# An expert mixture in four 32-column strips of TensorE, with float32 weights straight from an 18-chunk ring

**Profiler page.** How to read it: one execution, slowest core, us unless ns; L and a number is a source line. 1 busy time by engine, 2 the same in 40 slices (tenths; PEclk the granted TensorE clock), 3 DMA queues, 4 the chain that set the end, 5 groups by cost and what they waited for, 6 DMA issues and landing times.

```text
span 2401.1 us, 34575 instructions
## 1 busy us (share of the span) xinstructions
PE 2350.0 (98%) x12246; PEld 1960.3 (82%) x12246; DVE 1772.0 (74%) x2021; ACT 1361.9 (57%) x1495; POOL 295.8 (12%) x353
## 2 busy tenths in 40 slices
PE   9999999999989999999999999999999999999997
PEld 8888888888778888888878888887788888888886
DVE  7565566465779888888865677666688888888864
ACT  5233233232457777777774455444267777777762
POOL 1000000000111112111121101000111211121111
PEclk9999999999999999999999999999999999999999
DMA  7323333222589999999972533332699999999941
GB/s 253 123 92 128 110 110 128 73 91 92 202 330 394 394 390 389 396 394 389 393 222 56 140 96 103 89 101 80 215 366 389 390 394 394 389 388 396 353 143 44
DMA packets 209775, 577.41 MB, mean 240 GB/s; under 512 B 23185, under 2 KB 64657, under 8 KB 209553
## 3 DMA queue, kind: packets, MB, share of 16 engines
q1 hardware_dynamic: 195056, 530.55, 59.3%
q0 software_dynamic: 14624, 45.63, 7.6%
HBM read 547.82 MB, written 30.43 MB: 241 GB/s over the span
## 4 chain that ended last, share of the span: by engine, by line
PE 93%; DVE 3%; DMA 1%; ACT 1%; issue 1%; SPq 0%; POOL 0%; DVEq 0%; POOLq 0%; ACTq 0%
PE bank L1716 44%; PE bank L1566 41%; PE bank L1489 4%; PE bank L1910 1%; PE bank L1892 1%; DVE d_parts L655 1%; DMA m_x<-rows_normed,idx_t 1%; PE bank L1496 0%; DMA raw<-in_ret_w_in 0%; ACT d_parts L646 0%; ACT xt L1107 0%; PE bank L1603 0%; DVE n_b L2462 0%; PE bank L1932 0%; DMA rows_summed<-m_y,idx_out 0%
## 5 line engine op out<-in xcount | busy, mean ns | idle before, releaser
L2318 DVE TENSOR_TENSOR w_parts<-wt,w_parts 128x2048 fp32r<-128x2048 f32 x384 | 874.3, 2289 | 132.0 <-ACT w_parts L1245 125.2
L1245 ACT CAST w_parts<-wt 128x2048 fp32r<-128x2048 f32 x384 | 734.0, 1913 | 190.8 <-PE bank L1716 182.5
L1716 PE MATMUL bank<-w_parts,m_xt 128*128 128x512 f32 x2976 | 689.5, 390 | 2.1 <-ACT m_y L1303 2.1
L1716 PEld LDWEIGHTS bank<-w_parts,m_xt 128*128 128x128 f32 x2976 | 556.0, 188 | 117.7 <-issue 2.9
L1716 PE MATMUL bank<-w_parts,m_hidt 128*128 128x512 f32 x1632 | 382.8, 393 | 3.0 <-DVE m_hidt L2310 3.0
L1566 PE MATMUL bank<-d_parts,xt 128*128 128x512 f32 (+1 forms) x1872 | 382.0, 360 | 1.9 <-DVE d_parts L655 1.8
L1716 PEld LDWEIGHTS bank<-w_parts,m_hidt 128*128 128x128 f32 x1632 | 305.7, 189 | 66.5 <-issue 3.3
L1566 PEld LDWEIGHTS bank<-d_parts,xt 128*128 128x128 f32 x1872 | 313.1, 189 | 54.8 <-issue 3.0
L655 DVE TENSOR_TENSOR d_parts<-raw,d_parts 128x512 fp32r<-128x512 f32 (+1 forms) x168 | 215.5, 1295 | 107.2 <-ACT d_parts L646 106.2
L646 ACT CAST d_parts<-raw 128x512 fp32r<-128x512 f32 (+1 forms) x168 | 183.4, 1107 | 195.7 <-PE bank L1566 185.3
L1566 PE MATMUL bank<-xt,d_parts 128*128 128x512 f32 (+1 forms) x1488 | 278.2, 342 | 5.4 <-DVE d_parts L655 3.1
(11 more groups left out here) (202 smaller groups left out, 2154.3 us busy)
## 6 DMA issues: line engine op xcount, KB each, us to landing
wt<-in_exp_w_gate SPq DMA_DIRECT2D x128, 1024.0 KB, 13.6
wt<-in_exp_w_up SPq DMA_DIRECT2D x128, 1024.0 KB, 14.5
wt<-in_exp_w_down SPq DMA_DIRECT2D x128, 1024.0 KB, 13.4
raw<-in_ret_w_in SPq DMA_DIRECT2D x32, 1024.0 KB, 5.1
raw<-in_na_w_in SPq DMA_DIRECT2D x24, 1024.0 KB, 5.2
raw<-in_ret_w_in SPq DMA_DIRECT2D x32, 512.0 KB, 4.6
raw<-in_ret_w_out SPq DMA_DIRECT2D x16, 1024.0 KB, 5.3
raw<-in_ple_w_gate SPq DMA_DIRECT2D x8, 1024.0 KB, 7.6
```

The lines of the kernel that those rows point to most:

```text
L1245: nc.scalar.copy(w_parts[c % RING][:, 0, :], wt[:, place // 2, place % 2 * 2048:place % 2 * 2048 + 2048])\
L1716: last = nc.tensor.matmul(b[:, :], lhs[x][:, 2 * k + j, :], w[:, part, j, f * HALF:(f + 1) * HALF], start=(k == j == 0 and x == part == 0) ...
L2318: v.tensor_tensor(w_parts[c % RING][:, 1, :], wt[:, k // 2, k % 2 * 2048:k % 2 * 2048 + 2048], w_parts[c % RING][:, 0, :].bitcast(F32), AL ...
```

**Old kernel.**

| what | value |
|---|---|
| median of three runs | 2402.29 us (2400.91 to 2403.64) |
| span of the profiled execution | 2401.1 us |
| PE busy | 2350.0 us (98%), 12246 matmuls |
| VectorE busy | 1772.0 us (74%); the mixture's low parts 874.3 us of it |
| ScalarE busy | 1361.9 us (57%); the mixture's high parts 734.0 us of it |
| DMA queue of the weights | 59.3% of the 16 engines' span, 530.55 MB |
| chain of waits that ended last | PE 93%; the mixture's products (L1716) 44% of the span |

**Reference program.**

```python
def expert_choice_moe(h, router_w, w_gate, w_up, w_down):
    ...
    aff = jax.nn.softmax((xt @ router_w).astype(F32), axis=-1)
    gates, idx = lax.top_k(aff.T, cap)
    xe = xt[idx]
    hid = jax.nn.silu(jnp.einsum('ecd,edf->ecf', xe, w_gate)) * jnp.einsum('ecd,edf->ecf', xe, w_up)
    ye = jnp.einsum('ecf,efd->ecd', hid, w_down) * gates[..., None].astype(h.dtype)
    y = jnp.zeros((n_tok, D), h.dtype).at[idx.reshape(-1)].add(ye.reshape(-1, D))
```

**Patch.** The split of the mixture's weights into two parts is gone, as are the part buffers; matmuls read the loaded float32 weights and float32 rows themselves. An expert's 1024 output columns are cut into four pieces of 256: three column strips of the array compute the first three pieces for 32 rows at a time, and the fourth strip computes the fourth piece, so that 12 matmuls of 256 columns with 32 stationary columns each cover a tile of a matrix (288 for an expert). The ring has 18 slots of 1 MB, freed when the products have read them. A chunk's load now gives each partition two neighbouring rows, 8 KB together, instead of two rows of 4 KB from two tiles. Rows and hidden rows are turned by VectorE in 32 x 32 blocks (in `m_xt` and `m_hidt`, three buffers each), in the column order that the loads ask for, and only the first expert's rows still by TensorE. Three experts are one turn of a loop; the down product of an expert follows gate and up of the next one.

```diff
-MOE_USES = ["g", "u", "y"]
-RING = 4
-LAST_DOWN = {8: 2, 9: 3, 10: 4, 11: 7}
+Q = 32
+WIDE = 256
+MOE_N = 3 * WIDE
+MATS = "guy"
+RING = 18
+STEPS = 3
+LOOPS = EXPERTS // STEPS - 1
+STREAM = 12 * EXPERTS
...
+def slot_loads(l, n):
+
+
+    earlier = sum(k % RING == n % RING for k in range(STREAM))
+    return 16 * (l * earlier + n // RING + 1)
...
-        wt = put("wt", [P, 6, 4096], 0)
+        wt = put("wt", [P, RING, 2048], 0)
...
-        w_parts = [put(f"w_parts{k}", [P, 2, 2048], kb, F32R) for k, kb in enumerate((96, 112, 128, 160))]
...
+        moe_x = [("x0", 4), ("x1", 5)]
+
+        def moe_keys(j, mats):
+            return [((mat, j, half), 2 * MATS.index(mat) + half) for mat in mats for half in range(2)]
...
 
             def moe_loads(l, first_half, second_half):
 
-                def load(c, n, place=None):
-                    place = c if place is None else place
-                    w = (exp_w_gate, exp_w_up, exp_w_down)[c // 4]
-                    dst = wt[:, place // 2, place % 2 * 2048:place % 2 * 2048 + 2048].rearrange("p (t f) -> p t f", t=2)
-                    sp.dma_start(dst, block_of(w[l, n], 2 * (c % 4), 2, 0, D)).then_inc(slot_full[place], 16)
+                def load(n, q=0):
+                    mat, k, e = chunk_of_stream(n)
+                    w = {"g": exp_w_gate, "u": exp_w_up, "y": exp_w_down}[mat]
+                    s = n % RING
+                    sp.dma_start(wt[:, s, :], w[l, at(e, STEPS, q), 2 * k * P:2 * (k + 1) * P, :]
+                                 .rearrange("(p t) f -> p (t f)", t=2)).then_inc(slot_full[s], 16)
...
+                with sp.Fori(0, LOOPS) as q:
+                    for n in range(RING, RING + 12 * STEPS):
+                        chunk_used(sp, l, n - RING, q)
+                        load(n, q)
+                for n in range(RING + 12 * STEPS * LOOPS, STREAM):
+                    chunk_used(sp, l, n - RING)
+                    load(n)
...
+                for c in range(2):
+                    chunk_used(sp, l, STREAM - STREAM % RING + c)
+                    chunk(f"ple{l}", c, srcs[c])
...
+                def silu(phase, j, q=0):
+                    for half in range(2):
+                        cols = slice(2 * WIDE * half, 2 * WIDE + WIDE * half)
+                        w = cols.stop - cols.start
+                        b, done = filled(act, f"{phase}{l}", ("g", j, half), q)
+                        bank_before(act, f"{phase}{l}", ("u", j, half), q)
+                        nc.scalar.activation(m_silu[:, cols], b[:, 0:w], ACT.Silu).then_inc(done, 1)
+
+                def output(phase, j, q, n, rows=m_y):
+                    if phase != "down":
+                        act.wait_ge(moe_y_free[l], n + 1 if isinstance(n, int) else at(j + 1, STEPS, q))
+                    b, done = filled(act, f"{phase}{l}", ("y", j, 0), q)
                     hold(act)
-                    nc.scalar.mul((m_y2 if phase == "down" else m_y)[:, f * HALF:(f + 1) * HALF], b[0:CAP, :],
-                                  gate_t[:, bass.ds(n, 1)]).then_inc(done, 1)
-
-                matmuls_done(act, f"route{l}", ("lg", 0))
-                for c in range(3):
-                    split(c, 0)
+                    nc.scalar.mul(rows[:, 0:2 * WIDE], b[0:CAP, 0:2 * WIDE], gate_t[:, bass.ds(n, 1)])
+                    for g in range(2):
+                        hold(act)
+                        ins = nc.scalar.mul(rows[g * Q:(g + 1) * Q, MOE_N:D], b[CAP:P, g * WIDE:(g + 1) * WIDE],
+                                            gate_s[CAP:P, g, bass.ds(n, 1)])
+                    ins.then_inc(done, 1)
+                    b, done = filled(act, f"{phase}{l}", ("y", j, 1), q)
+                    hold(act)
+                    nc.scalar.mul(rows[:, 2 * WIDE:MOE_N], b[0:CAP, 0:WIDE], gate_t[:, bass.ds(n, 1)])
+                    hold(act)
+                    nc.scalar.mul(rows[2 * Q:CAP, MOE_N:D], b[CAP:P, 0:WIDE], gate_s[CAP:P, 2, bass.ds(n, 1)])\
+                        .then_inc(done, 1)
...
-                def product_of_parts(phase, key, lhs, i, between=None):
-
-                    both = [fill(pe, f"{phase}{l}", f"{key}{f}", i) for f in range(2)]
+                def strips(phase, j, mat, lhs, q=0, between=None):
+
+
+                    (low, low_full), (high, high_full) = [fill(pe, f"{phase}{l}", (mat, j, half), q) for half in range(2)]
                     for k in range(4):
-                        c = 4 * MOE_USES.index(key) + k
-                        pe.wait_ge(moe_wl[l], chunk_count(phase, c, i))
-                        w = w_parts[c % RING][:, :, :].rearrange("p k (j f) -> p k j f", f=D)
-                        for f, (b, full) in enumerate(both):
-                            for j in range(2):
-                                for x, part in ((0, 0), (1, 0), (0, 1)):
-                                    last = nc.tensor.matmul(b[:, :], lhs[x][:, 2 * k + j, :],
-                                                            w[:, part, j, f * HALF:(f + 1) * HALF],
-                                                            start=(k == j == 0 and x == part == 0),
-                                                            stop=(k == 3 and j == 1 and part == 1))
-                            if k == 3:
-                                last.then_inc(full, 1)
-                        if k < 3:
-                            last.then_inc(moe_wused[l], 1)
+                        n = stream_chunk(phase, j, mat, k)
+                        pe.wait_ge(slot_full[n % RING], at(slot_loads(l, n), 32 if phase == "moe" else 0, q))
+                        w = wt[:, n % RING, :].rearrange("p (t f) -> p t f", t=2)
+                        for t in range(2):
+                            kt = 2 * k + t
+                            for r in range(3):
+                                out = low[:, r * WIDE:(r + 1) * WIDE] if r < 2 else high[:, 0:WIDE]
+                                for strip in range(4):
+                                    g, first = (strip, r * WIDE) if strip < 3 else (r, MOE_N)
+                                    last = nc.tensor.matmul(out[strip * Q:(strip + 1) * Q, :],
+                                                            lhs[:, kt, g * Q:(g + 1) * Q],
+                                                            w[:, t, first:first + WIDE],
+                                                            start=(kt == 0 and r != 1), stop=(kt == DT - 1 and r != 0))
+                                if kt == DT - 1 and r == 1:
+                                    last.then_inc(low_full, 1)
+                        last.then_inc(moe_wused[l] if k < 3 else high_full, 1)
                         if k == 1 and between is not None:
                             between()
...
+                def step(phase, j, n, q=0):
+                    columns_ready_of(n + 1, q)
+                    for mat in "gu":
+                        strips(phase, j, mat, m_xt[(j + 1) % STEPS], q)
+                    hidden_ready(n + 1, q)
+                    strips(phase, j, "y", m_hidt[j], q)
...
+                def input_columns(j, n, q=0):
+
+
+                    dve.wait_ge(moe_rows[l], at(16 * (n + 1), 0 if isinstance(q, int) else 16 * STEPS, q))
+                    for b in range(4):
+                        for g in range(CAP // Q):
+                            last = v.transpose(m_xt[j][b * Q:(b + 1) * Q, :, g * Q:(g + 1) * Q]
+                                               .rearrange("p (k t) n -> p k t n", t=2),
+                                               m_x[g * Q:(g + 1) * Q, :]
+                                               .rearrange("p (k q i t) -> p k q t i", q=4, i=Q, t=2)[:, :, b, :, :])
+                    last.then_inc(moe_xt_set[l], 1)
+
+                def hidden(phase, j, to, q=0):
+
+                    written = {"first": 0, "moe": j + 1, "end": STEPS * LOOPS + j + 1}[phase]
+                    if written:
+                        dve.wait_ge(moe_hidt_set[l], at(written, STEPS if phase == "moe" else 0, q))
+                    for half in range(2):
+                        cols = slice(2 * WIDE * half, 2 * WIDE + WIDE * half)
+                        drained(dve, f"{phase}{l}", ("g", j, half), q)
+                        b, done = filled(dve, f"{phase}{l}", ("u", j, half), q)
+                        v.tensor_tensor(m_hid[:, cols], m_silu[:, cols], b[:, 0:cols.stop - cols.start], ALU.mult)\
+                            .then_inc(done, 1)
+                    for half in range(2):
+                        drained(dve, f"{phase}{l}", ("u", j, half), q)
+                    for b in range(4):
+                        for g in range(CAP // Q):
+                            v.transpose(m_hidt[to][b * Q:(b + 1) * Q, 0:6, g * Q:(g + 1) * Q]
+                                        .rearrange("p (k t) n -> p k t n", t=2),
+                                        m_hid[g * Q:(g + 1) * Q, :]
```

(169 more changed lines are left out.)

215 lines of the change are left out of this document (49 added, 166 removed).

**Effect.** The edit hardly moved the run time (+0.19%).

| | before | after |
|---|---|---|
| median of 18 runs each | 2402.48 us (2400.16 to 2406.56) | 2406.94 us (2404.27 to 2413.34) |
| ratio after / before | | 1.0019 (95%: 1.0012 to 1.0026) |
| span of the profiled execution | 2401.1 us | 2405.3 us |
| PE busy | 2350.0 us | 2278.0 us |
| VectorE / ScalarE busy | 1772.0 / 1361.9 us | 1202.1 / 622.1 us |

What follows compares the result with a forecast made beforehand. The prediction took TensorE and the transfers to bound the mixture together, with the transfers not allowing all of TensorE's gain. Per mixture, 12 us from rate plus 12 us from an earlier end, less 2, gave 44 us off: 2358 us, range 2295 to 2425.

Steps and rivals of the forecast that it cites:

- both limits: Inside the mixture, TensorE (34.0 us an expert) and the transfers (DMA share 1.03 at 391 GB/s) are at their limits together.
- the two gains of the sum: In each mixture, a faster transfer rate and an earlier end; the sum, with 2 us back, was 2 x 22 = 44 us off.
- a faster rate: Mixture's weight transfers: about 400 GB/s with 8 KB rows instead of 391, some 12 us a mixture.
- an earlier end: End of each mixture: without splits and part buffers, products end almost with the weights, some 12 us earlier a mixture.
- the speed of the strips: TensorE's mixture products: 288 x 0.11 = 31.7 us an expert, 2.3 us less, at most 75 us over 32 experts.
- The stronger fear: Mixture matmuls: two records block the strips behind them; 63 us an expert, kernel about 3300 us; slower overall had chance 0.26.
- the embedding's weights behind the queue: End of each mixture: embedding's weights arrive behind a saturated queue and are still split, perhaps 2 us back.

**Why the prediction was wrong.**

**The main cause.** The mixture streams 12.6 MB of float32 weights an expert, and the DMA engines were full before (share 1.03 at 391 GB/s) and after (1.02 at 395 GB/s). TensorE's own pace fell from 34.0 to 31.2 us an expert, but the weights come at about 34 us an expert (some 13.4 MB with the gathers, at 395 GB/s). With half of the products left out TensorE then waited 174 us for weights in the first mixture and the whole time was still 2383.7 us. So what the strips save turns into waiting. Two losses of the new kernel's own came on top, a late output at the end of each mixture (18.4 us) and gaps where TensorE's loop turns (6.4 us once the output was in time), and made of it 0.2% to the slow side, where 44 us less had been forecast. With both put right the kernel took 2382.13 us, some 20 us less than the old one and still less than half of the forecast. That both limits lay close together was forecast rightly; the steps that failed are the two gains of the sum, 12 us a mixture from a faster rate and 12 us (less 2) from an earlier end, and the turns of the loop, for which the sum had no term.

**Right: the speed of the strips.** The forecast took two records of 0.055 us for each matmul from the attention's two strips, and 31.7 us an expert; measured are 192 records in 10.4 us, 31.2 us an expert, where the old kernel took 34.0, and PE's busy time fell by 72 us (forecast: at most 75). The stronger fear, that the second record of a matmul blocks the other strips, didn't come true. The Trainium skill's page TensorEngine Tiling (Array Packing), section Key Properties, states that different tiles can load weights and multiply in parallel. This trace agrees, with four strips of 32 columns: a record of 256 columns costs 0.054 us, where two strips of 64 columns cost 0.055 us for a record of 128: twice the strips carried twice the columns in about the same time.

**Wrong in size: the rate of the transfers.** The forecast counted on 400 GB/s from 8 KB rows, from a 10 us stretch at 410, and 12 us a mixture. Measured are 395 (and 369 in that stretch), a gain of 1%: by the averages, 391.5 and 395.7 GB/s, the forecast's 13.3 MB an expert take 34.0 and 33.6 us, an estimate of 6 us a mixture in place of 12. In the new kernel the 8 KB rows did help, since with rows of 4 KB it took 2425.45 us against 2406.94; but about half of that only made up for what 4 KB rows lose there, 387.5 GB/s against the old kernel's 391.5. A 10 us stretch was no measure of what full engines carry over 500 us. The Trainium skill's page DMA: Bandwidth & Descriptors, section Specifications, gives 435 GB/s as the ceiling of the SBUF side and about 358 as the HBM limit of a core, a stack's 716 divided by two cores. Here, with the program on one core, the old and the new kernel held 391 to 399 GB/s over the 100 us stretches of these averages: above the lower figure, which did not bind, and below the higher.

**Wrong in sign: the end of the mixture.** The forecast let the products end 12 us earlier, beside the faster rate, and charged 2 us for the embedding's weights behind the queue. Measured, the embedding's products began 3.4 us later in the first mixture (1240.3 instead of 1236.9 us). The weights behind the queue were not charged where they hurt. ScalarE was told to split the embedding's first chunk before it took the output of expert 14; that chunk comes behind all expert weights, ScalarE sat idle 39.5 us for it, and TensorE waited 15.7 and 10.4 us for the output's PSUM banks. After the first of these stalls TensorE was granted 0.50 of its clock (1226 to 1230 us), its 1.2 GHz level, and half a matrix took 7.63 instead of 5.39 us. With the output taken first the kernel took 2388.54 us: this order alone cost 18.4 us, and without it the change is a gain of 0.5% (ratio 0.9950, 0.9934 to 0.9967). The embedding's products then began at 1228.9 us, 8 us earlier than in the old kernel, where the sum had 22 a mixture.

**Missed: the turns of the loop.** A turn of three experts is 1728 matmul records with as many weight loads, where the old loop's was 160 of each. TensorE idles 5.2 us at each turn in the first mixture and 4.3 to 5.3 us twice in the second, 44 us in all, and just behind a gap, at a granted clock of 0.50 for some 3 us, 384 records take 22.55 instead of 20.93 us. The old loop showed no such gap: a stretch of 100 us over its turns had PE busy throughout. The Trainium skill's page Runtime: NRT & Kernel Launch, section Instruction fetch mechanics, states that TensorE's instruction memory holds 2048 instructions, that it is refilled in sequence, and that a taken branch whose target isn't in its current window of two pages stalls until that page is fetched. The gaps at the turns agree with such a stall. With the loop written out they vanished. The profile's instruction queue shows the loading too: it moved no packet in the old kernel from 800 to 1200 us, 15 packets of 16 KB in one turn of the new loop (905 to 1005 us), and 14 in 100 us (800 to 900 us) with the loop written out, where TensorE had no such gap. So loading in sequence left no gap that the trace shows; the jump back did. From what length of a loop is not shown: with half of the products left out a turn has 864 matmul records and as many weight loads, and the gaps in the first mixture were still 3.9 to 5.2 us. Without the gaps the time fell by 6.4 us only (2388.54 to 2382.13), because the waits for weights rose by 40 us, from 13.6 us in both mixtures to 53.8: a second showing that the transfers were the limit. With half of the bytes loaded and the loop in place the gaps fell to 3.0 to 3.8 us each in the first mixture, so about a third of a gap goes with the full transfers.

**What the parts were worth.** The rows of 8 KB 18.5 us; the ring of 18 instead of 12 nothing (2388.54 and 2388.85 us, both with the output taken first); the removal of 570 us of work on VectorE and 740 us on ScalarE was not tried by itself, but in the old kernel TensorE waited for these two engines only 2.6 us in the first mixture.

**Open.** Why rows of 4 KB moved 391.5 GB/s in the old kernel and 387.5 in the new one, and why the second mixture has two gaps at each turn, was not settled, nor at what length of TensorE's loop such gaps begin. The recorded landings of single shares of a chunk were about 10 us later than TensorE's first use of the chunk; no reading here rests on them.

**What to carry to other kernels.**

Where an engine shows no idle time and the DMA share is 1.0 in the same stretch, price a faster engine by the bytes over the rate first: the smaller of the two gains is all that there is to get, and a deeper ring added nothing to it here. When a queue is kept full, look for every engine that waits in order for something at its end: work that others need must stand ahead of such a wait. And a loop body that grows tenfold can cost microseconds at each turn; look for idle time put down to issue at the first instruction of a turn.

**What the runs showed of the hardware that was not expected.**

A matmul on float32 data with 32 stationary columns cost 0.108 us for 256 columns when four strips alternate (96 matmuls, 192 records, in 10.4 us). A loop of 1728 matmul records idled 5.2 us at a turn in the first mixture with the DMA engines full and 3.0 to 3.8 us with them at a share of 0.68; the same matmuls written out had no such gap.
